# Feed-forward 1 with seven half-depth products in place of eight, and its output product in four passes

**Profile.** The page is one execution under the profiler, slowest core; times in us unless marked ns, Lnnn a source line. Parts: engine busy times, 40 slices in busy tenths (PEclk is TensorE's granted clock), DMA queues, the critical chain, the costliest instruction groups (busy, mean ns, idle before and its releaser), DMA issues.

```text
span 1076.4 us, 13710 instructions; the slowest of 8 cores (1067.9 to 1076.4 us)
## 1 busy us (share of the span) xinstructions
PE 1032.7 (96%) x5544; PEld 889.0 (83%) x5544; DVE 552.4 (51%) x976; ACT 223.1 (21%) x372; POOL 122.8 (11%) x231
## 2 busy tenths in 40 slices
PE   6999999999999999999999999999886997899997
PEld 5888888888888888888888888888676997899997
DVE  7353555456555567747577364346942972322202
ACT  6331111111111201112021120233443011220000
POOL 6300000056000000000000000024344300000000
PEclk9999999999999999999999999999988878999999
DMA  8032022111111131615416257110287927968880
GB/s 260 20 102 59 20 59 59 49 51 35 63 40 59 40 79 45 115 62 99 83 48 114 59 98 219 40 59 28 71 265 214 284 51 222 334 215 285 282 276 23
DMA packets 50078, 123.46 MB, mean 115 GB/s; under 512 B 9824, under 2 KB 23648, under 8 KB 49248
## 3 DMA queue, kind: packets, MB, share of 16 engines
q1 hardware_dynamic: 48288, 120.21, 39.4%
q10 hardware_dynamic: 1728, 2.38, 0.6%
HBM read 112.77 MB, written 11.89 MB: 116 GB/s over the span
## 4 chain that ended last, share of the span: by engine, by line
PE 89%; DVE 5%; issue 2%; DMA 2%; ACT 1%; SPq 0%; POOL 0%; DVEq 0%; POOLq 0%; ACTq 0%
PE bank L318 23%; PE bank L320 22%; PE bank L319 22%; PE bank L1306 8%; PE bank L1332 4%; PE bank L919 3%; PE bank L1216 2%; DVE z_parts_sb L408 1%; PE bank L1247 1%; PE bank L1032 1%; DMA x_reg_sb<-x 1%; DVE ta_sb L574 1%; DMA y_dram<-tb_sb 1%; PE bank L1099 1%; PE bank L1102 1%
## 5 line engine op out<-in xcount | busy, mean ns | idle before, releaser
L318 PE MATMUL bank<-z_parts_sb,split_parts_sb 128*128 128x512 f32 x736 | 289.4, 393 | 8.1 <-DVE z_parts_sb L408 6.1
L320 PE MATMUL bank<-z_parts_sb,split_parts_sb 128*128 128x512 f32 x736 | 287.2, 390 | 0.0
L319 PE MATMUL bank<-z_parts_sb,split_parts_sb 128*128 128x512 f32 x736 | 287.2, 390 | 0.0
L318 PEld LDWEIGHTS bank<-z_parts_sb,split_parts_sb 128*128 128x128 f32 x736 | 138.7, 188 | 41.1 <-DVE z_parts_sb L408 7.3
L320 PEld LDWEIGHTS bank<-z_parts_sb,split_parts_sb 128*128 128x128 f32 x736 | 138.7, 188 | 29.3
L319 PEld LDWEIGHTS bank<-z_parts_sb,split_parts_sb 128*128 128x128 f32 x736 | 138.8, 189 | 28.1
L318 PE MATMUL bank<-hid_parts_sb,split_parts_sb 128*128 128x512 f32 x336 | 131.0, 390 | 0.2 <-DVE z_parts_sb L299 0.2
L320 PE MATMUL bank<-hid_parts_sb,split_parts_sb 128*128 128x512 f32 x336 | 130.7, 389 | 0.0
L319 PE MATMUL bank<-hid_parts_sb,split_parts_sb 128*128 128x512 f32 x336 | 130.7, 389 | 0.0
L560 DVE TENSOR_TENSOR acc_reg_sb<-acc_reg_sb,bank 128x512 f32<-128x512 f32 x128 | 86.0, 685 | 49.4 <-PE bank L320 48.8
L299 DVE TENSOR_TENSOR split_parts_sb<-raw_reg_sb,split_parts_sb 128x1024 fp32r<-128x1024 f32 x67 | 82.5, 1242 | 52.7 <-ACT split_parts_sb L294 52.0
(11 more groups left out here) (269 smaller groups left out, 1083.7 us busy)
## 6 DMA issues: line engine op xcount, KB each, us to landing
raw_reg_sb<-w_prefix SPq DMA_DIRECT2D x70, 512.0 KB, 4.1
z_own_sb<-w_own SPq DMA_DIRECT2D x68, 512.0 KB, 5.9
hid_own_sb<-w_own SPq DMA_DIRECT2D x35, 512.0 KB, 5.6
tables_dram<-x_reg_sb SPq DMA_DIRECT2D x12, 512.0 KB, 6.6
x_reg_sb<-x SPq DMA_DIRECT2D x8, 512.0 KB, 12.0
x_reg_sb<-x SPq DMA_DIRECT2D x2, 2048.0 KB, 14.6
tables_dram<-taps_dram SPq DMA_DIRECT2D x32, 64.0 KB, 3.5
hid_own_sb<-tables_dram SPq DMA_DIRECT2D x1, 2048.0 KB, 10.1
```

The costliest lines, as they stand in the source:

```text
L318: nc.tensor.matmul(out, ll, rh_, start=first, stop=False)
L319: nc.tensor.matmul(out, lh, rh_, start=False, stop=False)
L320: return nc.tensor.matmul(out, lh, rl, start=False, stop=last)
```

**Timings so far.**

| core 4, the slowest | |
|---|---|
| profiled execution, its span | 1076.4 us (the cores: 1067.9 to 1076.4 us) |
| PE busy | 1032.7 us, 96% |
| DVE busy | 552.4 us, 51% |
| ACT busy | 223.1 us, 21% |
| POOL busy | 122.8 us, 11% |
| chain that ended last | PE 89%, DVE 5%, issue 2%, DMA 2% |
| the same by line | L318, L319, L320 (the three matmuls of `three`) 23%, 22%, 22% |
| mean granted TensorE clock, 60 to 680 us | 1.00 |
| DMA in the last 161 us | 237 GB/s at a share of 0.71 |

**Reference program.**

```python
def rms_norm(x, g):
    y = x * lax.rsqrt(jnp.mean(x * x, axis=-1, keepdims=True) + EPS)
    return y * g

def swiglu(h, w_in, w_out):            # w_in (1024, 5632), w_out (2816, 1024)
    a, b = jnp.split(h @ w_in, 2, axis=-1)
    return (jax.nn.silu(a) * b) @ w_out

def encoder_layer(x, ...):
    h = x + 0.5 * rms_norm(swiglu(rms_norm(x, ffn1_pre_g), ffn1_w_in, ffn1_w_out), ffn1_post_g)
    z = rms_norm(h, mix_pre_g)
    proj = z @ w_in + b_in             # u_ssm, u_pool and the gates
    ...                                # S5 branch, pooling branch, gated merge, output projection
    h = h + rms_norm(merged @ w_out, mix_post_g)
    h = h + 0.5 * rms_norm(swiglu(rms_norm(h, ffn2_pre_g), ffn2_w_in, ffn2_w_out), ffn2_post_g)
    return h, ...
```

**Modification.** Feed-forward 1 becomes two parts. In the first, `x` is normalized ahead of the product (`x_norm` reads the factor from PSUM), three hidden tiles are computed as before (`pe_plain_tile`, 96 matmuls each), and the other 19 in rounds: depth, the pair gate and value, and the pair of column blocks are each cut in two, and the 2x2 product is built of seven half-depth products of 12 matmuls each (Winograd's form of Strassen's scheme). Sums of the weights are made for each round by VectorE, sums of `x` once; the sums of the products are made in PSUM, where one product is accumulated on another, and by VectorE and ScalarE. The hidden tiles go to DRAM in float32. In the second part, the output product is done in four passes, one for each block and half of the output; a pass holds 4 PSUM banks over all 22 hidden tiles, and each of its 22 steps loads half a weight unit and one hidden tile (256 KB each), splits both, and takes 12 matmuls. The accumulator's additions are gone; residual and norms of the first block run during passes three and four. The four stretches of table matmuls stay, at other places, and the preparation on VectorE is spread over the rounds anew. Lines that only move buffers, semaphores and banks are left out below.

```diff
-RAW_SLOTS, SPLIT_SLOTS = 3, 3
+HALF = UNIT // 2
+KT = DT // 2
+RAW_SLOTS, RAW_HALVES, SPLIT_SLOTS = 4, 8, 9
...
+PLAIN = 3
+PLAIN_ORDER = [(0, 0), (1, 0), (0, 1), (1, 1), (2, 0), (2, 1)]
...
+def round_products(h):
+    return ["P2", "P6", "P5", "P7", *(["P1"] if h + 1 < HT else []), "P4", "P3"]
...
+        def load_half(sp, s):
+            if s < RAW_HALVES:
+                h, q = HT - 2 + s // 4, s // 2 % 2
+                sp.wait_ge(w_ready, split_at(h, ("S4", "A22")[q]) + 1)
+            else:
+                sp.wait_ge(w_ready, N_STEP + s - RAW_HALVES + 1)
+            p, h = divmod(s // 2, PASS)
+            if s >= 2 * STEPS:
+                src = a["w_u"][s - 2 * STEPS]
+            elif s % 2 == 0:
+                src = a["w_out1"][p % 2, h]
+            else:
+                sp.wait_ge(hid_stored[2 * (p // 2) + h % 2], 16 * (h // 2 + 1))
+                src = hid_dram[p // 2, h]
+            sp.dma_start(raw_half[s % RAW_HALVES], src).then_inc(half_loaded[s % RAW_HALVES], 16)
...
+        def hi_part(act, n, src):
+            wait_slot(act, n)
+            nc.scalar.activation(w_hi[n % SPLIT_SLOTS], src, ACT.Copy).then_inc(w_hi_done, 1)
+        def lo_part(dve, n, src):
+            dve.wait_ge(w_hi_done, n + 1)
+            i = n % SPLIT_SLOTS
+            tt(w_lo[i], src, w_hi[i].bitcast(F32), ALU.subtract).then_inc(w_ready, 1)
...
+        def w_sums(dve, h):
+            a11, a21, a22 = unit_raw(h, 0)[:, 0, :], unit_raw(h, 1)[:, 0, :], unit_raw(h, 1)[:, 1, :]
+            u = 2 * h + 1
+            dve.wait_ge(w_loaded[u % RAW_SLOTS], 16 * (u // RAW_SLOTS + 1))
+            tt(a11, a11, a21, ALU.subtract).then_inc(s_made, 1)
+            tt(a21, a21, a22, ALU.add).then_inc(s_made, 1)
+            dve.wait_ge(s_made, 4 * (h - PLAIN) + 1)
+            tt(s2_buf, a22, a11, ALU.subtract).then_inc(s_made, 1)
+        def w_sum4(dve, h):
+            dve.wait_ge(s_made, 4 * (h - PLAIN) + 3)
+            a12 = unit_raw(h, 0)[:, 1, :]
+            tt(a12, a12, s2_buf, ALU.subtract).then_inc(s_made, 1)
...
+        def x_square(act, b, m):
+            act.wait_ge(x_loaded[4 * b + m // 2], 16)
+            nc.scalar.activation(x_squares[b][:, m, :], xres[b][:, m, :], ACT.Square).then_inc(x_squared, 1)
...
+        def x_norm(dve, b, m):
+            x = xres[b][:, m, :]
+            stt(x, x, vec(V_PRE1 + m), STAT_BANK[b][:, :], ALU.mult, ALU.mult).then_inc(xn_done, 1)
+        def x_hi(act, b, m):
+            act.wait_ge(xn_done, DT * b + m + 1)
+            nc.scalar.activation(z_place(b, m)[0], xres[b][:, m, :], ACT.Copy).then_inc(zhi_done, 1)
+        def x_lo(dve, b, m):
+            dve.wait_ge(zhi_done, DT * b + m + 1)
+            hi, lo = z_place(b, m)
+            tt(lo, xres[b][:, m, :], hi.bitcast(F32), ALU.subtract).then_inc(z_ready, 1)
...
+        def t_sum(dve, i):
+            for k in range(2):
+                b11, b21, b12, b22 = (x_quarter(b, half, k) for b in range(NB) for half in range(2))
+                if i == T1:
+                    tt(b11, b12, b11, ALU.subtract).then_inc(t_made, 1)
+                elif i == T3:
+                    tt(b12, b22, b12, ALU.subtract).then_inc(t_made, 1)
+                elif i == T2:
+                    dve.wait_ge(t_made, T_MADE[T1] + k + 1)
+                    tt(b22, b22, b11, ALU.subtract).then_inc(t_made, 1)
+                else:
+                    dve.wait_ge(t_made, T_MADE[T2] + k + 1)
+                    tt(b21, b21, b22, ALU.subtract).then_inc(t_made, 1)
...
+        def product(pe, out, n, i, first):
+            pe.wait_ge(w_ready, n + 1)
+            for k in range(KT):
+                mm = three(out[:, :], w_at(n, k), (z_in_hi[i][:, k, :], z_in_lo[i][:, k, :]), first and k == 0, k == KT - 1, not first)
+            mm.then_inc(pe_done, 1)
+        def pe_p1(pe, h):
+            if h >= PLAIN + 2:
+                pe.wait_ge(v0_done, h - 1 - PLAIN)
+            product(pe, X[h % 2], split_at(h, "A11"), B11, True)
+        def pe_round(pe, h):
+            i = h - PLAIN
+            pe.wait_ge(c11_done, i)
+            product(pe, Z, split_at(h, "A12"), B21, True)
+            pe.wait_ge(p1_done, i + 1)
+            pe.wait_ge(t_ready, 2)
+            product(pe, X[h % 2], split_at(h, "S2"), T2, False)
+            pe.wait_ge(c12_done, i)
+            pe.wait_ge(t_ready, 4)
+            product(pe, Y, split_at(h, "S1"), T1, True)
+            pe.wait_ge(u2_done, i + 1)
+            pe.wait_ge(t_ready, 6)
+            product(pe, X[h % 2], split_at(h, "S3"), T3, False)
+            if h + 1 < HT:
+                pe_p1(pe, h + 1)
+            pe.wait_ge(u3_done, i + 1)
+            pe.wait_ge(t_ready, 8)
+            product(pe, X[h % 2], split_at(h, "A22"), T4, False)
+            pe.wait_ge(c22_done, i + 1)
+            product(pe, Y, split_at(h, "S4"), B22, False)
...
+        def act_u2(act, h):
+            act.wait_ge(pe_done, product_done(h, "P6"))
+            act.wait_ge(hid_stored[2 + h % 2], 16 * (h // 2))
+            nc.scalar.activation(u2[h % 2], X[h % 2][:, :], ACT.Copy).then_inc(u2_done, 1)
...
+        def dve_c11(dve, h):
+            dve.wait_ge(pe_done, product_done(h, "P2"))
+            dve.wait_ge(p1_done, h - PLAIN + 1)
+            tt(p1[h % 2], p1[h % 2], Z[:, :], ALU.add).then_inc(c11_done, 1)
+        def dve_c22(dve, h):
+            dve.wait_ge(u3_done, h - PLAIN + 1)
+            tt(u3, u3, Y[:, :], ALU.add).then_inc(c22_done, 1)
+        def dve_c12(dve, h):
+            dve.wait_ge(pe_done, product_done(h, "P3"))
+            tt(u2[h % 2], u2[h % 2], Y[:, :], ALU.add).then_inc(c12_done, 1)
+        def dve_hidden(dve, h, b):
+            i = h - PLAIN + 1
+            if b == 0:
+                dve.wait_ge(v0_done, i)
+                dve.wait_ge(c11_done, i)
             else:
+                dve.wait_ge(v1_done, i)
+                dve.wait_ge(c12_done, i)
+            x = hid_place(h, b)
+            tt(x, x, (v0, u3)[b], ALU.mult).then_inc(hid_made, 1)
...
+        def pass_bank(p, m):
+            return bank[4 * (p % 2) + m]
+        def pe_step(pe, t):
+            p, h = divmod(t, PASS)
             if h == 0:
+                if p == 0:
+                    pe.wait_ge(hid_made, 2 * PLAIN)
+                    pe.wait_ge(prep_ev, 12)
+                elif p == 1:
+                    pe.wait_ge(v0_done, HT - PLAIN)
+                    pe.wait_ge(c12_done, HT - PLAIN)
+                    pe.wait_ge(c11_done, HT - PLAIN)
+                else:
+                    pe.wait_ge(evicted, 4 * (p - 1))
+                    pe.wait_ge(sq_done, 4 * (p - 1))
+                    if p == 3:
+                        pe.wait_ge(row_done, 1)
+            pe.wait_ge(w_ready, N_STEP + 2 * t + 2)
+            hid = w_hi[(N_STEP + 2 * t + 1) % SPLIT_SLOTS], w_lo[(N_STEP + 2 * t + 1) % SPLIT_SLOTS]
+            for m in range(4):
+                mm = three(pass_bank(p, m)[:, :], w_at(N_STEP + 2 * t, m), hid, h == 0, h == PASS - 1)
+            mm.then_inc(pe_done, 1)
+        def evict(dve, p, m):
+            dve.wait_ge(pe_done, step_done(PASS * p + PASS - 1))
+            cp(acc[p // 2][:, 4 * (p % 2) + m, :], pass_bank(p, m)[:, :]).then_inc(evicted, 1)
...
+        RESIDUAL_STEPS = [52 + 3 * i // 2 for i in range(DT + 2)]
...
+            for t in range(STEPS):
+                load_half(sp, 2 * t + 8)
+                load_half(sp, 2 * t + 9)
+                if t < NB:
+                    store_hidden(sp, HT - 1, t)
+                if t == 4:
+                    sp_store_table(sp, 3)
+                if t == 10:
+                    sp_convolution(sp, 3)
+                if t == 14:
+                    sp.wait_ge(tables_stored, 48 * 4)
+                    for b in range(NB):
+                        sp.dma_start(xres[b], a["x"][b]).then_inc(x_back[b], 16)
...
+            for h in range(PLAIN, HT - 1):
+                w_hi_part(act, h + 1, "A12")
+                w_hi_part(act, h + 1, "S2")
+                act_u2(act, h)
+                w_hi_part(act, h + 1, "S1")
+                w_hi_part(act, h + 1, "S3")
+                act_u3(act, h)
+                if h + 2 < HT:
+                    w_hi_part(act, h + 2, "A11")
+                act_value1(act, h)
+                act_p1(act, h + 1)
+                w_hi_part(act, h + 1, "A22")
+                if h == 5:
+                    act_sines(act)
+                act_value0(act, h)
+                w_hi_part(act, h + 1, "S4")
...
+            early = {4: lambda: prep_step_sizes(dve, st), 5: lambda: prep_angles(dve, st), 6: lambda: prep_input_weights(dve, st),
+                     7: lambda: prep_powers(dve, st)}
+            late = {4: lambda: prep_magnitudes(dve, st), 6: lambda: prep_input_matrix(dve, st), 7: lambda: prep_turned_powers(dve, st)}
             for j in range(4):
+                early[9 + 3 * j] = lambda j=j: prep_inputs(dve, st, j)
+                late[9 + 3 * j] = lambda j=j: prep_outputs(dve, st, j, 0)
```

(239 more changed lines are left out.)

833 lines of the change are left out of this document (373 added, 460 removed).

**Effect.** Faster: a run takes 3.1% less time than it did.

The changed kernel takes 1044.53 us (median), the kernel before 1076.81 us. The ratio is 0.9692, with a 95% interval of 0.9677 to 0.9706: 33 us less (0.0308 x 1076.8). One of the changed kernel's four executions, at 1065.71 us, ran with two cores of one die at a lower granted clock, and the ratios here leave such executions out. The profiled executions span 1042.2 and 1076.4 us, both slowest on core 4.

What follows compares the result with a forecast made beforehand. The prediction took TensorE to bound feed-forward 1. From 1076 us it took 52 for matmuls and 6 at the seam, and added 10 (6 for VectorE's sums, 4 in the passes): 1028 us, range 1013 to 1052 us.

Steps and rivals of the forecast that it cites:

- the seam to the mixing product: Between passes and mixing product: the first block's residual runs under the passes, so about 6 us of waits should go.
- VectorE's sums: In the rounds: VectorE's work fits on average, but a table's long chain can make a sum late; 6 us allowed.
- loads in the passes: In the output product's passes: reload of x and the residual beside the splits cost another 4 us.
- The start: Ahead of the first matmul: should change little; the factor comes first, but GpSimd no longer squares beside VectorE.
- The main cause: Feed-forward 1, bound by TensorE: 12 of 96 matmuls fall away in each of 19 tiles, 228 in all, 52 us.
- strongest way to a slower kernel: VectorE's operations stretch beside GpSimd's; rounds last 22.5 us, not 19.1, kernel ends at 1093 us; slower by over 0.2%: 0.04.
- about 14 us of waits: From first split matmul to first own product: the part of 790.5 us left beside matmuls, tables and statistics.
- The term for the reload of x: In the passes: reloading x (4 MB) and the residual beside the splits cost 4 us together.
- The rate of a step: In the passes: a step loads 512 KB in 2.73 us, 192 GB/s, below the last stage's 237 GB/s.

**Why the forecast of faster held, and where its size was off.**

The change was forecast to bring the kernel from 1076 to 1028 us: 52 us less for the matmuls, 6 less at the seam to the mixing product, 6 more for VectorE's sums and 4 more for loads in the passes. It brought it to 1044.5 us, inside the range of 1013 to 1052 us. The start, the passes and the rest behind u cost 24 us more than forecast, VectorE and the seam 11 us less; that the total lies well inside the range owes something to the luck that these misses partly cancel.

**The main cause was right.** The kernel got faster because 12 of 96 matmuls fell away in each of 19 hidden tiles, and TensorE is what bounds them. 228 matmuls at 0.227 us are 52 us. With the eighth product put back in every round, three rounds took 66.99 us in place of 58.85, the stretch up to the passes grew by 51 us on every core, and the kernel took 48 us more than the changed one and ended 1.4% slower than the kernel before. Everything else in the change together costs about 15 us.

**VectorE in the rounds: overestimated.** It was to cost 6 us, because a round has 16 of its operations on 512 columns and a table's long chain besides. The rounds showed one wait, of 0.7 us at 460 us, and that for ScalarE; from 60 to 440 us TensorE has none. VectorE was busy 78% of the time (137.68 of the 177 us from 252 us on), and in the program's order most sums are made several products ahead of their use. (Of the 16 operations 13 are from SBUF and 3 from PSUM, not 11 and 5; the sum stays 11.1 us.) The forecast's strongest way to a slower kernel was that VectorE's operations stretch beside GpSimd's until a round lasts 22.5 us in place of 19.1. It did not come near: three rounds take 58.85 us with their tables, and where GpSimd is busy for 32 of 50 us, VectorE's splits take 741 ns in place of 696 and TensorE stands still for 0.07 us.

**The seam to the mixing product: right, and twice as large.** 6 us were forecast and 11.6 came: the stretch of the mixing product's first tiles, u, fell from 62.2 to 50.7 us, since residual and norm of the first block are done during the passes. Of the 50.7 us, 192 matmuls at 0.227 us are 43.6. The forecast took the 6 out of about 14 us of waits between the first split matmul and the first own product; it had counted 24 matmuls into that stretch that lay ahead of it, so the waits were 5.4 us more.

**The start: a step that failed.** It was said to change little, because GpSimd no longer squares beside VectorE, and was put at nothing. The chain's first split matmul, at 23.18 us, was taken for TensorE's first, and it was its 25th. Before, TensorE began at 9.94 us on `x` as it was loaded, since the normalization's factor was applied behind the product. Now all squares, their sum, the root and the factor come first, and it begins at 26.25 us; the last square of the first block is there at 13.30 us, and TensorE's own matmuls of one column that sum them end at 18.36 us. With the 24 matmuls that were already done, this cost 8.5 us.

**The passes' loads: the mechanism was named, the size was not.** The term for the reload of x, 4 us with the residual beside the splits, was mis-sized. The residual cost nothing, as TensorE never waits from 540 us to the end of the passes. On the slowest core the passes take 259.7 us; 1056 matmuls at 0.227 us and two pairs of statistics (3.4 us) are 243.1. The 16.6 us above that are in the main two waits, 5.1 and 7.1 us, and the slower clock that followed each; the six cores without the first wait need 249.4 to 253.2 us. The rate of a step, 512 KB in 2.73 us, was compared with what DMA had reached elsewhere, but not with what was already in the queue: hidden tiles being stored, table 3, its convolution, and 4 MB of x, all within 60 us. With the reload later and in two halves the second wait is gone on all cores and 10 us come back. The cause of the first wait stays open.

**What was not foreseen.** The first gate weights now go to a buffer that u's splits use to the end, and stand in the queue behind the loads that bring u back, so TensorE waits 11.6 us for them, where at about that place it had waited 7.6 us ahead of the scan's first product. The rest of the kernel got 3.2 us longer. With these weights ahead of a 2 MB table the kernel took 5 us less than the changed one; the stretch itself got 2 us shorter on the mean of the cores, since most of the wait moved to the table. With this and the later reload together the kernel takes 1029.6 us, a ratio of 0.955.

The sum with measured sizes on the slowest core, in us: -51.8 for the matmuls, +8.5 for the start, +16.6 for the passes, -11.6 at the seam, +3.2 behind it, and one further wait of 0.7: -34.4, where the spans of the two profiles differ by 34.2.

The clock's part shows in TensorE's timeline behind the second wait of the passes:

```profile
531.85 0.80 PE L400 MATMUL bank<-ring_parts_sb 128*128 128x512 f32 x1 [7.13 <-DVE ring_parts_sb L343]
532.45 0.63 PE L401 MATMUL bank<-ring_parts_sb 128*128 128x512 f32 x1
532.87 0.63 PE L402 MATMUL bank<-ring_parts_sb 128*128 128x512 f32 x1
533.30 0.63 PE L400 MATMUL bank<-ring_parts_sb 128*128 128x512 f32 x1
```

Behind 7.13 us of idleness the matmuls start 0.43 us apart, not 0.227, the lower of the two levels (1.2 and 2.4 GHz); the granted clock of 500 to 540 us is 0.91. The Trainium skill says the same in "TensorE: Matmul & The Clock Gate", section "What's actually happening": the gate is set "based on how busy the PE has been recently". The trace agrees.

**What to carry to other kernels.**

Where the matrix engine bounds a stretch and the other engines keep some of it free (here 22% of VectorE's time), a product fewer is worth its full time, even with several more sums per round beside it; the price is paid at the ends, in a later first matmul, in buffers that stay in use longer, and in loads that pile up at the stage change. Sum up what is in the DMA queue over the tens of microseconds around such a change, not the mean rate of the stage, and move what has no deadline out of it. The first matmul in a chain of waits need not be the engine's first: look at the engine's own timeline before pricing a start.

**What the runs showed of the hardware.**

Loads issued beside much other traffic are each stretched: two loads of 256 KB took 16.20 and 17.58 us from issue to landing at a DMA share of 0.91 and 0.96 (211 and 275 GB/s), against a median of 4.1 us.

VectorE's operations in the residual, from two SBUF operands, take 0.68 to 0.74 us alone and 1.77 us when an addition of GpSimd is under way as they begin. VectorE's timeline, and then GpSimd's:

```profile
750.31 0.68 DVE L755 SCALAR_TENSOR_TENSOR x_reg_sb<-ta_sb,x_reg_sb 128x512 f32<-128x512 f32 x1
750.91 1.77 DVE L734 SCALAR_TENSOR_TENSOR big_parts_sb<-x_reg_sb,vecs_sb,big_parts_sb 128x512 fp32r<-128x512 f32 x1
```

```profile
750.42 1.72 POOL L493 TENSOR_TENSOR big_own_sb<-big_own_sb 128x512 f32<-128x512 f32 x1 [1.91 <-ACT big_own_sb L484]
```

The Trainium skill, "SBUF — State Buffer", section "SBUF: two separate sides", describes this as an exclusive lock on a port pair that the two engines share, held for a whole instruction. The trace agrees: the operation that had begun 0.11 us ahead of the addition took its 0.68 us, and the one that began during it ended 0.54 us behind the addition, at 752.68 us, as if it had stood still until then. In this kernel it cost little, since TensorE had u's first half to do meanwhile and waited for 1.2 us in all of u.
